# Expert stage: token rows of the dot products in PSUM, one pair of banks for the sums of V, turned back in two halves

## The diff under test

The token rows of the tile in work live in banks 4 and 5. The product reads them there in place of HR. The opening turns tiles 1, 2, 3 and then 0 (in layer 1: 1 and then 0), copies all but the last to HR and leaves tile 0 in the banks. At the end of a tile, ACT copies the next tile's rows from HR into the banks (`place_rows`), behind the last gelu of the old tile; DVE's first dots of a tile wait for that. HR has one part less.

The sums of V always use banks 2 and 3. PE's first product of a tile therefore waits for ACT's copy of the tile before (`y_kept`), which moves up: from behind the diagonals of group 4 of the new tile to behind those of group 0.

The transposes go to bank 6, four at a time (at the end of a stage to banks 2 and 3), at groups 5 and 9 of the next tile, and DVE adds a half after group 8 and the other after group 12. Bank 6 is shared with the scores, so waits keep the two apart (`scores_in`, `y_added`).

```diff
+    Y_BANK, ROWS_BANK, SPARE_BANK = 2, 4, 6
+    def rows(self):
+        return self.A.ps[:, self.ROWS_BANK:self.ROWS_BANK + 2, :].rearrange("p b c -> p (b c)")
+    def turned(self, t, k):
+        bank = self.Y_BANK + k // 4 if t == self.n_t - 1 else self.SPARE_BANK
+        return self.A.ps[:, bank, (k % 4) * P:(k % 4 + 1) * P]
...
     def dots(self, dve, g):
-        if s == 0:
-            dve.wait_ge(m.rows_kept.sem, self.rows_kept + t + 1)
+        if g == 0:
+            dve.wait_ge(m.rows_turned.sem, self.rows_turned + self.n_t)
+        elif s == 0:
+            dve.wait_ge(m.rows_placed.sem, self.at(m.rows_placed, t))
...
-            dve.tensor_tensor_reduce(rows[:, :], rows[:, :], self.HR[:, t, :], 1.0, 0.0, ALU.mult, ALU.add,
+            dve.tensor_tensor_reduce(rows[:, :], rows[:, :], self.rows(), 1.0, 0.0, ALU.mult, ALU.add,
...
-    def finish(self, dve, t):
+    def finish(self, dve, t, half):
-        dve.wait_ge(m.y_turned.sem, self.at(m.y_turned, t + 1))
+        dve.wait_ge(m.y_turned.sem, self.at(m.y_turned, 2 * t + half + 1))
-        for k in range(KD):
+        for k in range(4 * half, 4 * half + 4):
...
-        dve.drain()
+        dve.drain().then_inc(m.y_added.sem, 1)
...
-            if g > per and g % per == 12:
-                self.finish(dve, g // per - 1)
+            if g > per and g % per in (8, 12):
+                self.finish(dve, g // per - 1, g % per // 4 - 2)
...
+    def place_rows(self, act, t):
+        act.wait_ge(m.dots_done.sem, self.at(m.dots_done, t * self.per))
+        act.activation(self.rows(), self.HR[:, t - 1, :], ACT.Copy).then_inc(m.rows_placed.sem, 1)
...
                 self.gelu(act, g)
+                if (g + 1) % per == 0 and g + 1 < self.total:
+                    self.place_rows(act, (g + 1) // per)
...
                 self.diagonals(act, v)
-                if v > per and v % per == 4:
+                if v and v % per == 0:
                     self.keep(act, v // per - 1)
...
     def weigh(self, pe, g):
+        if g == 0:
+            pe.wait_ge(m.psum_free.sem, self.last_product + 4)
+        elif s == 0:
+            pe.wait_ge(m.y_kept.sem, self.at(m.y_kept, t))
...
+    def turn(self, pe, t, half):
+        if half == 0:
+            pe.wait_ge(m.y_kept.sem, self.at(m.y_kept, t + 1))
+            if t < self.n_t - 1:
+                made = min(keys.total, (t + 1) * keys.PIECES + 3)
+                pe.wait_ge(m.scores_in.sem, keys.base[m.scores_in] + made)
+        elif t < self.n_t - 1:
+            pe.wait_ge(m.y_added.sem, self.at(m.y_added, 2 * t + 1))
+        for k in range(4 * half, 4 * half + 4):
+            mm = pe.transpose(self.turned(t, k), self.Y[:, k * P:(k + 1) * P], A.const[:, C_IDENT:C_IDENT + P])
...
             if i == 1 and q + 2 < keys.total:
+                if q % keys.PIECES == 1 and q > keys.PIECES:
+                    pe.wait_ge(m.y_added.sem, self.at(m.y_added, 2 * (q // keys.PIECES)))
                 keys.tensor(pe, q + 2)
...
-                if v > per and v % per == 5:
-                    self.turn(pe, v // per - 1)
+            if per < g < self.total and g % per in (5, 9):
+                self.turn(pe, g // per - 1, g % per // 4 - 1)
...
 class Opening:
+    def token_tile(self, n):
+        return (n + 1) % self.n_t
...
-        if j == 1 and n < self.n_t:
+        if j == 1 and n < self.n_t - 1:
             act.wait_ge(m.rows_turned.sem, self.turned + n + 1)
             act.activation(self.HR[:, n, :], self.bank(), ACT.Copy).then_inc(m.rows_kept.sem, 1)
...
-        HR = m.sb(ctx, "h_rows", [P, n_t, D])
+        HR = m.sb(ctx, "h_rows", [P, n_t - 1, D])
```

More of the change, by code:

```diff
@@ L1680, in __init__ @@
         self.early_rows = self.early * GROUP
-        self.rows_kept = 0
+        self.rows_turned = 0
         self.base = {}
         for sig, n in ((m.dots_done, self.total), (m.gelu_done, self.total), (m.weights_in, self.total), (m.diagonals_in, self.total),
-                       (m.v_weighed, self.total), (m.y_kept, n_t), (m.y_turned, n_t)):
+                       (m.v_weighed, self.total), (m.y_kept, n_t), (m.y_turned, 2 * n_t), (m.y_added, 2 * n_t), (m.rows_placed, n_t - 1)):
             self.base[sig] = sig.at(0)
@@ L1791, in gated @@
         dve.tensor_tensor(hid, hid, self.GATE[:, g * GROUP:(g + 1) * GROUP], ALU.mult).then_inc(m.weights_in.sem, 1)
-    def finish(self, dve, t):
+    def finish(self, dve, t, half):
         m, A = self.m, self.A
-        dve.wait_ge(m.y_turned.sem, self.at(m.y_turned, t + 1))
+        dve.wait_ge(m.y_turned.sem, self.at(m.y_turned, 2 * t + half + 1))
         col = self.c0 + t * P
         stream = 1 if col < T else 0
-        for k in range(KD):
-            bank, at = self.turned(k)
-            dve.scalar_tensor_tensor(A.x[:, k, col:col + P], A.ps[:, self.banks(t) + bank, at],
+        for k in range(4 * half, 4 * half + 4):
+            dve.scalar_tensor_tensor(A.x[:, k, col:col + P], self.turned(t, k),
                                      A.mod[:, 5 * KD + k, stream:stream + 1], A.x[:, k, col:col + P], ALU.mult, ALU.add)
-        dve.drain()
+        dve.drain().then_inc(m.y_added.sem, 1)
     def vector(self, dve):
@@ L1820, in vector @@
                 dve.drain().then_inc(self.m.gate_in.sem, 1)
-            if g > per and g % per == 12:
-                self.finish(dve, g // per - 1)
+            if g > per and g % per in (8, 12):
+                self.finish(dve, g // per - 1, g % per // 4 - 2)
         self.gated(dve, self.total - 1)
-        self.finish(dve, self.n_t - 1)
+        for half in range(2):
+            self.finish(dve, self.n_t - 1, half)
         if self.beside is not None:
@@ L1848, in keep @@
         act.wait_ge(m.v_weighed.sem, self.at(m.v_weighed, (t + 1) * self.per))
-        act.activation(self.Y[:, :], self.A.ps[:, self.banks(t):self.banks(t) + 2, :].rearrange("p b c -> p (b c)"), ACT.Copy)\
+        act.activation(self.Y[:, :], self.A.ps[:, self.Y_BANK:self.Y_BANK + 2, :].rearrange("p b c -> p (b c)"), ACT.Copy)\
             .then_inc(m.y_kept.sem, 1)
+    def place_rows(self, act, t):
+        m = self.m
+        act.wait_ge(m.dots_done.sem, self.at(m.dots_done, t * self.per))
+        act.activation(self.rows(), self.HR[:, t - 1, :], ACT.Copy).then_inc(m.rows_placed.sem, 1)
     def scalar(self, act):
@@ L1889, in weigh @@
             for half in range(2):
-                mm = pe.matmul(self.A.ps[:, self.banks(t) + half, :], self.DIAG[:, (g % DIAGONALS) * GROUP + r, :],
+                mm = pe.matmul(self.A.ps[:, self.Y_BANK + half, :], self.DIAG[:, (g % DIAGONALS) * GROUP + r, :],
                                rows[:, half * 512:(half + 1) * 512], start=(s + r == 0), stop=(s + r == SLOTS - 1))
         mm.then_inc(m.v_weighed.sem, 1)
[L1894 to L1899, removed]
+    def turn(self, pe, t, half):
+        m, A, keys = self.m, self.A, self.keys
+        if half == 0:
[7 more added lines that the diff above has]
+            mm = pe.transpose(self.turned(t, k), self.Y[:, k * P:(k + 1) * P], A.const[:, C_IDENT:C_IDENT + P])
         mm.then_inc(m.y_turned.sem, 1)
     def tensor(self, pe):
-        keys, per, some = self.keys, self.per, self.some
+        m, keys, per, some = self.m, self.keys, self.per, self.some
         if self.early > 1:
@@ L1923, in tensor @@
                     self.beside.tensor_part(pe, g - some - own, 8)
-        self.turn(pe, self.n_t - 1)
+        for half in range(2):
+            self.turn(pe, self.n_t - 1, half)
 class Opening:
@@ L1934, in __init__ @@
         m.rows_turned.passed(n_t)
-        m.rows_kept.passed(n_t)
+        m.rows_kept.passed(n_t - 1)
+    def token_tile(self, n):
+        return (n + 1) % self.n_t
     def bank(self):
-        return self.A.ps[:, 4:6, :].rearrange("p b c -> p (b c)")
+        return self.experts.rows()
     def tensor(self, pe, j, n):
@@ L1947, in tensor @@
             out = self.bank()
+            c = self.c0 + self.token_tile(n) * P
             for k in range(KD):
-                mm = pe.transpose(out[:, k * P:(k + 1) * P], A.h[:, k, self.c0 + n * P:self.c0 + (n + 1) * P], A.const[:, C_IDENT:C_IDENT + P])
+                mm = pe.transpose(out[:, k * P:(k + 1) * P], A.h[:, k, c:c + P], A.const[:, C_IDENT:C_IDENT + P])
             mm.then_inc(m.rows_turned.sem, 1)
@@ L2031, in peer @@
         opening = Opening(m, A, norm, keys, experts, HR, n_t, c0, plan)
-        experts.rows_kept = opening.kept
+        experts.rows_turned = opening.turned
         product = Product(m, A, 4, split, (c0, width), buffers, loop=False, deep=2, head=norm, beside=opening,
@@ L3182, in program @@
         m.dots_done, m.gelu_done, m.weights_in = (Signal(m, n) for n in ("dots_done", "gelu_done", "weights_in"))
-        m.y_kept, m.y_turned = Signal(m, "y_kept"), Signal(m, "y_turned")
+        m.y_kept, m.y_turned, m.y_added = (Signal(m, n) for n in ("y_kept", "y_turned", "y_added"))
+        m.rows_placed = Signal(m, "rows_placed")
         m.totals = Signal(m, "totals")
```

## The computation

```python
scores = einsum('bthpd,hpkd->bthpk', queries, subkeys)      # 8 heads, 2 halves, 128 keys
s1, i1 = top_k(scores[..., 0, :], 16); s2, i2 = top_k(scores[..., 1, :], 16)
top, pos = top_k(all 256 sums s1 + s2, 16)                  # 16 experts of 16384 per head
eidx = ...                                                  # 8 * 16 = 128 experts per token
gate = softmax(top)
act = gelu(einsum('ted,td->te', u[eidx], h))                # one row of U per token and expert
y = einsum('te,ted->td', gate * act, v[eidx])               # one row of V per token and expert
x = x + g2 * y
```

## The kernel as it stood

| What | us |
|---|---|
| Median of three timed runs | 4158.63 |
| Span of the profiled execution | 4275.6 |
| Of it, requests for rows in layer 0 | 491 to 2034 |
| Of it, requests for rows in layer 1 | 2382 to 3134 |

### Its profile

The page is one execution under the profiler, slowest core; times in us unless marked ns, Lnnn a source line. Parts: engine busy times, 40 slices in busy tenths (PEclk is TensorE's granted clock), DMA queues, the critical chain, the costliest instruction groups (busy, mean ns, idle before and its releaser), DMA issues. The chain is left out here.

```text
span 4275.6 us, 45081 instructions
## 1 busy us (share of the span) xinstructions
PE 3480.2 (81%) x15340; PEld 2243.2 (52%) x15340; DVE 2421.0 (57%) x5200; ACT 1342.5 (31%) x2777; POOL 1773.6 (41%) x1680
## 2 busy tenths in 40 slices
PE   7988878888887777767776777676779989999899
PEld 4855632223333222222576522222259879999699
DVE  3365545566556656654356655666555565655555
ACT  3264311111111111111355211111144554545543
POOL 0010466667777777777010477777720020000200
PEclk9999888999998999899888989999989999999999
DMA  5222389999999999999221799999954524544244
GB/s 196 97 80 108 137 305 384 397 405 404 388 397 373 369 351 365 356 359 369 83 99 58 274 363 371 362 360 359 365 197 167 189 79 158 188 165 178 79 165 151
DMA packets 246386, 1095.98 MB, mean 256 GB/s; under 512 B 27281, under 2 KB 30609, under 8 KB 227345
## 3 DMA queue, kind: packets, MB, share of 16 engines
q0 software_dynamic: 221184, 805.40, 49.7%
q1 hardware_dynamic: 24976, 287.73, 18.1%
HBM read 1091.97 MB, written 1.05 MB: 256 GB/s over the span
## 5 line engine op out<-in xcount | busy, mean ns | idle before, releaser
L1890 PE MATMUL ps<-v_rows,diagonal 128*128 128x512 f32 x3072 | 1558.1, 658 | 542.1 <-ACT diagonal L1842 262.0
L1782 DVE CUSTOM_DVE_ANT_0 u_rows<-u_rows,h_rows 128x1024 f32<-128x1024 f32 x768 | 939.8, 1227 | 870.9 <-DMA u_rows<-in_u,experts 791.0
L1890 PEld LDWEIGHTS ps<-v_rows,diagonal 128*128 128x128 f32 x3072 | 610.8, 208 | 1466.9 <-issue 1020.7
L1746 POOL DMA_INDIRECT u_rows<-in_u,experts x768 | 847.0, 1103 | 349.1 <-issue 218.0
L1756 POOL DMA_INDIRECT v_rows<-in_v,experts x768 | 791.4, 1031 | 381.9 <-issue 217.3
L1833 ACT ACTIVATE hidden<-hidden 128x2 f32<-128x2 f32 x384 | 78.0, 203 | 1827.0 <-DVEq L1784 1013.3
L2959 DVE TENSOR_TENSOR weights_low<-ring,weights_high 128x1024 fp32r<-128x1024 f32 (+2 forms) x344 | 396.9, 1162 | 378.6 <-ACT weights_high L2952 377.5
L2590 PE MATMUL ps<-h_high,weights_high 128*128 128x256 f32 x1664 | 486.5, 292 | 17.3 <-DVE h_low L2467 15.3
L2590 PE MATMUL ps<-h_low,weights_high 128*128 128x256 f32 x1664 | 474.4, 285 | 0.0
L2590 PE MATMUL ps<-h_high,weights_low 128*128 128x256 f32 x1664 | 474.1, 285 | 0.0
L2952 ACT ACTIVATE weights_high<-ring 128x1024 fp32r<-128x1024 f32 (+2 forms) x344 | 336.9, 988 | 140.9 <-PE ps L2590 71.6
(11 more groups left out here) (363 smaller groups left out, 4344.8 us busy)
## 6 DMA issues: line engine op xcount, KB each, us to landing
ring<-in_ffn_gu SPq DMA_DIRECT2D x44, 2048.0 KB
ring<-in_w_in SPq DMA_DIRECT2D x26, 2048.0 KB
ring<-in_w_mod SPq DMA_DIRECT2D x24, 2048.0 KB
ring<-in_ffn_down SPq DMA_DIRECT2D x32, 1408.0 KB
ring<-in_peer_wq SPq DMA_DIRECT2D x8, 2048.0 KB
u_rows<-in_u,experts POOLq DMA_INDIRECT x768
v_rows<-in_v,experts POOLq DMA_INDIRECT x768
ring<-in_w_out SPq DMA_DIRECT2D x4, 2048.0 KB
```

What stands on the lines that cost most here:

```text
L1746: pool.indirect_dma_start(self.UROWS[self.u_slot(n)][:, :], None, m.dram["u"], bass.IndirectOffsetOnAxis(ap=self.IDX[:, n:n + 1], axis=0)) ...
L1782: dve.tensor_tensor_reduce(rows[:, :], rows[:, :], self.HR[:, t, :], 1.0, 0.0, ALU.mult, ALU.add, self.HID[:, t % 2, s + r:s + r + 1])
L1890: mm = pe.matmul(self.A.ps[:, self.banks(t) + half, :], self.DIAG[:, (g % DIAGONALS) * GROUP + r, :], rows[:, half * 512:(half + 1) * 512] ...
```

## On the chip

The edit saved 2.4% of the run time.

| | us |
|---|---|
| Changed kernel, median of four runs | 4059.47 (4057.22 to 4069.16) |
| Kernel before, median of four runs | 4154.61 (4149.66 to 4171.39) |
| Ratio | 0.9758, 95% interval 0.9726 to 0.979 |
| Predicted | 4046, range 3975 to 4115 |
| Span of the profiled execution, after | 4067.4 |

The change makes the kernel 2.4% faster, 95 us. The spans of the two profiled executions differ by much more, 4275.6 against 4067.4, 208 us. One of them is not typical, and the first experiment shows which.

What follows compares the result with a forecast made beforehand. POOL's issue of row requests, held by DVE products with two SBUF inputs, was taken as the bound. -115 - 5 + 5 - 1 = -116 us of the 4275.6 us span, scaled to -113 from 4158.63, gave 4046 us, range 3975 to 4115.

Steps and rivals of the forecast that it cites:

- The bound and the hold: Expert stages: POOL, 94% taken, sets the pace; its requests are held while DVE multiplies two SBUF operands.
- (a): Late stretches of both expert stages: token rows in PSUM end the hold, 1.452 to 1.338 us per request, -115 us.
- 760:1300: Stretch with weight loads beside the gathers: DMA full at 399 GB/s, ends 0 and -25, taken -5 us.
- the sign: First expert stage shorter by some 55 to 60 us, the second likewise.
- The product's duration: DVE's product with an operand in PSUM: taken 1.23 us, lower end 1.227, upper end 2.107.
- (b): Four handovers between token tiles: waits for ACT's copies into PSUM and of Y, ends 0 and +32, taken +5 us.
- (c): Turning back in halves in bank 6: adds beside transposes at the end of each stage, -1 us.
- A: Rival for the late stretches: the DMA engines' occupancy is the bound, -62, scaled 4098 us; chance 0.12.
- B: Rival: all is won, 418 GB/s throughout the gathers, -214, scaled 3950 us; chance 0.10.
- C: Rival: the product still holds POOL's requests, or slows towards 2.1 us; about 4160 us; chance 0.05.
- D: Rival: a memory limit at today's rate, nothing moves faster whoever asks; 4160 us; chance 0.02.
- E: Rival: handovers drain the pipeline, about 8 us each, +32, 4190 us; chance 0.04.

Runs made afterwards that it cites:

- the first experiment: The kernel before, without an edit, traced once more: 4153.9 us in that run, span 4151.9.
- rows_sbuf: The changed kernel with one thing undone, the dot products reading the token rows from SBUF again: 4150.85 us, ratio to the kernel before 0.9964.
- the control: The second trace of the kernel before, without an edit: 4153.9 us in that run, span 4151.9.

## Review

### Why the prediction was right, and where it was not

**The bound and the hold: right.** POOL paced the stage, because products with two SBUF inputs held its requests; shown by undoing one operand (88 us back), by halves, and by putting a similar time on POOL another way (94 us). The inference in the Trainium skill (SBUF — State Buffer, section Who interferes with whom) that two SBUF inputs leave descriptor generation alone does not hold for these indirect requests: with both inputs in SBUF their mean is 1.03 us (rows_sbuf), with one in PSUM 0.95.

**The size of (a), -115: the time was near by luck, by two errors of which one takes back most of the other.** The step that failed is "700 + 650 us for 481 + 449 requests, 1.452 us each": right for that execution, but undisturbed the kernel's pace is 550/409 = 1.345 and 450/335 = 1.343, with requests of 1.04 us and not 1.071 and 1.082. I had seen that the span stood 117 us above the median and scaled all by 0.973, in place of asking which stage held the 117 us. The two expert stages held it: from the first request to the last product of V they take 81 and 48 us longer in the first trace than in the control. The second is the pace to come: 1.338 us, from the 399 GB/s of 760:1300 taken for a ceiling. It was 1.267 and 1.261, and 414 GB/s. The disturbance had lowered the 399 too (410 in the control). So the first error made the gain too large by 0.108 us per request, the second too small by 0.074. 0.114 us was forecast, from 1.452 to 1.338, and 0.080 came, from 1.344 to 1.264, on the same 1,010 requests: 81 us and not 115 (with the 11 of 760:1300, below, 92, beside 85 us between the spans of control and after and 95 between the medians). The stages bear it out: from the first request to the last product of V they are 46 and 35 us shorter than in the control, where 55 to 60 each was the sign.

**760:1300, -5:** 375 requests became 383, 2.1% of 540, -11 us. The control already moved 410 GB/s there; 418 had been my upper end, 415 came. In this stretch POOL was not full before, 387.67 + 375 x 0.30 = 500 of 540 us in the control.

**The product's duration, 1.23:** 1.221. Nothing of the upper end of 2.1. (At that end the sum, 5.26 us a group, would still have been under the new 5.35, so "out of reach" did not follow from it.)

**(b), +5:** nearer to 0. In the changed kernel, the first dots and the first weighing of the last tile of layer 0:
```profile
1585.44 1.22 DVE L1787 CUSTOM_DVE_ANT_0 u_rows<-u_rows,ps 128x1024 f32<-128x1024 f32 x1 [3.87 <-DMA u_rows<-in_u,experts]
...
1598.52 1.00 ACT L1854 ACTIVATE y<-ps 128x1024 f32<-128x1024 f32 x1
1599.57 1.98 PE L1907 MATMUL ps<-v_rows,diagonal 128*128 128x512 f32 x4 [2.24 <-ACT y L1854]
```
The copy into PSUM has a row of its own now:
```profile
L1861 ACT ACTIVATE ps<-h_rows 128x1024 f32<-128x1024 f32 x4 | 4.0, 1010 | 0.0
```
At all four handovers DVE waits for rows of U (2.28 to 3.87 us; in the control 2.28 to 3.41 before the same products) and not for the copy; the copy lies under that wait. PE does wait for the copy of Y, up to 2.24 us (0.07 at the first handover), and the time does not show it: the run with all of this and the SBUF operand was no slower than before.

**(c), -1:** after the copy of Y at the end of layer 0 the adds end 4.14 us from its start, before 4.37 (control): 0.23 us, and 0.21 at the end of layer 1, half of what I gave it.
```profile
1916.97 1.02 ACT L1854 ACTIVATE y<-ps 128x1024 f32<-128x1024 f32 x1 [9.49 <-PE ps L1907]
...
1918.05 1.09 PE L1921 MATMUL ps<-const,y 128*128 128x128 f32 x8 [1.11 <-ACT y L1854]
1918.74 2.37 DVE L1804 SCALAR_TENSOR_TENSOR x<-ps,mod,x 128x128 f32<-128x128 f32 x8 [12.82 <-PE ps L1921]
```

**The rivals.** A (occupancy is the bound) asked for 4098 and a share that stops the gain; the share rose only from 1.00 to 1.02 while the rate rose by 6%, so the share did include waiting. B's premise (all at 418) came nearly true, 414 GB/s, from a better start than I read, so its 3950 did not come. C is excluded by the requests at 0.95 us, D by 414 GB/s, E by the handovers above.

### What to carry to other kernels

Set an issuing engine's busy time plus its fixed gap per request against the stretch: POOL looked 77% busy in the control's 1300:1850 and was at 99.7%. Undo the one operand alone, to see that it and not the handovers around it made the gain. Where requests come in two lengths, look what ran on DVE when the long ones began, and move one of its two SBUF operands to PSUM. And when a trace's span stands 3% above the timed runs, trace the same kernel again before sizing a term from a rate in it.

### What the runs showed of the hardware that was not expected

- A small POOL instruction (a memset of 0.12 us) between two indirect requests was free: it lay in the 0.30 us gap. Two memsets cost 0.10 us a request.
- A request that starts inside a product with two SBUF inputs ends 0.81 us after it; with 0.15 us of the product left that is hardly late, and the 12 of the control that started in its first 0.04 us were not held.
- 16 DMA engines took gathers of 4 KB rows at 412 to 415 GB/s over 550 us once requests came every 1.27 us.
- Taking the hold from one of two products in a group removed only a quarter of the extra in the mean request.
